# Up-projection blocks with three seven-product chunks in nine of eleven places, a two-bank wait at a block's head, and an earlier copy in the dilated heads

### What is the reference?

```python
D_MODEL, SEQ, DEPTH, D_FF, CONV_WIDTH = 2048, 256, 2, 5632, 3

def conv_ffn(h, w_up, conv_w, conv_b, w_down):
    u = h @ w_up                                   # (256, 2048) @ (2048, 11264)
    c = u.shape[-1]
    u = lax.conv_general_dilated(u, conv_w[:, None, :].astype(u.dtype), window_strides=(1,),
                                 padding=[(CONV_WIDTH - 1, 0)],
                                 dimension_numbers=('NWC', 'WIO', 'NWC'),
                                 feature_group_count=c) + conv_b
    gate, val = jnp.split(u, 2, axis=-1)
    return (jax.nn.silu(gate) * val) @ w_down      # (256, 5632) @ (5632, 2048)

def reference(x, ...):
    h = x
    for i in range(DEPTH):
        y = rmsnorm(h, ln_mix[i])
        if i % 2 == 0:
            h = h + diff_attention(y, ...)         # layer 0
        else:
            h = h + dilated_attention(y, ...)      # layer 1: y @ w_qkv (2048 x 12288), 8 heads, 3 groups
        h = h + conv_ffn(rmsnorm(h, ln_ffn[i]), f_w_up[i], f_conv_w[i], f_conv_b[i], f_w_down[i])
    return h
```

### What does the change do?

Blocks 1 to 9 of an up stage now use the order THREE, and blocks 0 and 10 use TWO. `combine` signals its first step, which reads the last of p1 and p6, with a semaphore of its own (`p6_out`). The head of the next block, and the head of the down stage, waits for this signal alone; it waits for the whole of `combine` only ahead of its first product into the upper two banks (`upper_free`). In the dilated heads VectorE's copy `b_take` moves from behind to ahead of the weight additions and the split issued at entry 3.

```diff
--- before.py
+++ after.py
@@ -67,7 +67,7 @@
          ("std", 7))
 MIXED = (4, 5, 6)
 PAIRS, HALVES = FB // 2, 2
-UP_ENTRIES = [THREE if t % 2 else TWO for t in range(FB // 4)]
+UP_ENTRIES = [THREE if 0 < t < FB // 4 - 1 else TWO for t in range(FB // 4)]
 
 
 def down_pass(plain, groups):
@@ -355,7 +355,7 @@
         hi_ready, lo_ready, used = sem("w_hi_ready"), sem("w_lo_ready"), sem("w_used")
         sum_ready = sem("w_sum_ready")
         mix_ready, mix_hi, mix_lo = sem("mix_ready"), sem("mix_hi"), sem("mix_lo")
-        p1_out, combined, u_summed = sem("p1_out"), sem("combined"), sem("u_summed")
+        p1_out, p6_out, combined, u_summed = sem("p1_out"), sem("p6_out"), sem("combined"), sem("u_summed")
         dve_chain = sem("dve_chain")
         warm_ready, piece_hi, piece_lo = sem("warm_ready"), sem("w_piece_hi"), sem("w_piece_lo")
 
@@ -1133,8 +1133,8 @@
                 p1, p6, p7, p5 = (psum[:, up_bank(layer, 1 - odd) + i, :] for i in range(4))
                 dve.wait_ge(p1_out, tg + 1)
                 chunk_used(dve, c)
-                chain.step(nc.vector.tensor_tensor(u[:, 1, :], p6, u[:, 0, :], ALU.add))
-                chain.settle()
+                nc.vector.tensor_tensor(u[:, 1, :], p6, u[:, 0, :], ALU.add).then_inc(p6_out, 1)
+                dve.wait_ge(p6_out, tg + 1)
                 chain.step(nc.vector.tensor_tensor(u[:, 2, :], p5, u[:, 1, :], ALU.subtract))
                 chain.settle()
                 nc.vector.tensor_tensor(u[:, 1, :], p7, u[:, 1, :], ALU.add)
@@ -1650,14 +1650,14 @@
                 for e in range(B_HEAD):
                     if e == 0 and is_turn(h, 0):
                         split_b(c + LEAD)
+                    if e == 3:
+                        b_take(c + e, h, odd)
                     if e + LEAD + 1 == B_ONES[0]:
                         b_add_weights(c + B_ONES[0], c + B_SUMS[0])
                     split_ahead(c, e)
                     for one, to in zip(B_ONES[1:], B_SUMS[1:]):
                         if e + LEAD + 3 == one:
                             b_add_weights(c + one, c + to)
-                    if e == 3:
-                        b_take(c + e, h, odd)
                     if is_turn(h, 0):
                         begin(2, G_MIX + KB, e)
                         if e == 0:
@@ -1921,10 +1921,12 @@
 
             SQUARE = ((0, 0, 1), (0, 1, 2), (1, 0, 0), (1, 1, 3))
 
-            def plain_square(c, x, own, start, stop, high_made, low_made):
+            def plain_square(c, x, own, start, stop, high_made, low_made, upper_free=None):
 
                 high_made()
                 for half, i, tile in SQUARE:
+                    if half == 1 and i == 0 and upper_free is not None:
+                        upper_free()
                     for m in range(M):
                         high(x[i], m, c, tile, psum[:, own + 2 * half + m, :], start and i == 0)
                 low_made()
@@ -1977,7 +1979,7 @@
                 low(mix[0], 0, c, 0, psum[:, other + 3, :], stop)
                 low(x[1], 1, c, 3, psum[:, own + 1, :]).then_inc(used, 1)
 
-            def up_entry_of(c, t, e, own, other):
+            def up_entry_of(c, t, tg, e, own, other):
 
                 def high_made():
                     pe.wait_ge(hi_ready, c + 1)
@@ -1986,9 +1988,12 @@
                     lo_made(pe, c)
 
                 what, j = UP_ENTRIES[t][e]
+                def upper_free():
+                    at_least(pe, combined, tg)
+
                 x = [xT[:, 2 * j + i, :, :] for i in range(2)]
                 if what == "std":
-                    plain_square(c, x, own, j == 0, 2 * j + 2 == KB, high_made, low_made)
+                    plain_square(c, x, own, j == 0, 2 * j + 2 == KB, high_made, low_made, upper_free if j == 0 else None)
                 else:
                     i = MIXED.index(j)
                     mix = [mixT[:, s, i, :, :] for s in range(4)]
@@ -2008,8 +2013,7 @@
 
             def up_block(layer, n, c, t):
                 tg, odd = UP_BLOCKS * layer + t, t % 2
-                if t > 0:
-                    pe.wait_ge(combined, tg)
+                at_least(pe, p6_out, tg)
                 for e, (what, j) in enumerate(UP_ENTRIES[t]):
                     if t == 0:
                         pe.wait_ge(xT_lo, KB * n + 2 * j + 2)
@@ -2021,7 +2025,7 @@
                             pe.wait_ge(gate_taps, tg)
                     if j == MIXED[0] and what == "sum" and t > 0:
                         pe.wait_ge(val_taps, tg)
-                    up_entry_of(c + e, t, e, up_bank(layer, odd), up_bank(layer, 1 - odd))
+                    up_entry_of(c + e, t, tg, e, up_bank(layer, odd), up_bank(layer, 1 - odd))
                     if t == 0:
                         begin(n, e)
                     elif e == 0:
@@ -2036,7 +2040,7 @@
                     if e == BLOCK_FIRST[h_block(e)]:
                         pe.wait_ge(xs_lo, splits[0] + h_block(e) + 1)
                     if e == 0:
-                        pe.wait_ge(combined, last)
+                        pe.wait_ge(p6_out, last)
                     if e == DOWN_END[0] + 1:
                         pe.wait_ge(down_combined, HALVES * layer + 1)
                     if layer == 0 and e == DOWN_END[1]:
@@ -2056,7 +2060,10 @@
                     elif e in DOWN_END:
                         end_square(c + e, x, own, down_quarter)
                     elif what == "std":
-                        plain_square(c + e, x, own, j == 0, False, high_made, low_made)
+                        def upper_free():
+                            pe.wait_ge(combined, last)
+
+                        plain_square(c + e, x, own, j == 0, False, high_made, low_made, upper_free if e == 0 else None)
                     else:
                         f = DOWN_FAST.index(e if what == "one" else e - 2)
                         begun = f == 0 or DOWN_ENTRIES[DOWN_FAST[f - 1]][1] != p
```

### Where does the old version spend its time?

One profiled execution on the slowest core, in us unless ns is written; L12 is line 12 of the kernel. 1 busy time (PEld: TensorE's weight loads), 2 busy tenths in 40 slices (PEclk: granted clock), 3 DMA queues, 4 the chain that ended last, 5 costly groups with the idle time before them and its releaser, 6 DMA issues.

```text
span 2503.0 us, 30597 instructions
## 1 busy us (share of the span) xinstructions
PE 2495.3 (100%) x11847; PEld 2093.8 (84%) x11847; DVE 2106.8 (84%) x2373; ACT 1422.0 (57%) x1535; POOL 28.9 (1%) x36
## 2 busy tenths in 40 slices
PE   9999999999999999999999999999999999999999
PEld 8988988888888888888888888888888888888887
DVE  6656666999999999998778888776699999999998
ACT  6545555655656566556545545544566665666654
POOL 1000000000000000000000000000000000000000
PEclk9999999999999999999999999999999999999999
DMA  8554554646455557576556666654465655645654
GB/s 282 185 159 159 185 194 137 233 152 235 168 195 193 190 187 245 169 227 192 157 162 188 187 202 182 187 168 152 141 231 172 221 183 170 217 168 202 238 173 161
DMA packets 362227, 472.28 MB, mean 189 GB/s; under 512 B 18997, under 2 KB 215813, under 8 KB 361968
## 3 DMA queue, kind: packets, MB, share of 16 engines
q1 hardware_dynamic: 360448, 465.64, 56.9%
q0 software_dynamic: 1408, 4.76, 0.6%
q10 hardware_dynamic: 240, 0.10, 0.0%
HBM read 468.31 MB, written 3.68 MB: 189 GB/s over the span
## 4 chain that ended last, share of the span: by engine, by line
PE 93%; DVE 3%; ACT 2%; issue 1%; DMA 1%; SPq 0%
PE psum L1907 41%; PE psum L1911 20%; PE psum L1793 8%; PE psum L1794 8%; PE psum L1800 8%; PE psum L2005 1%; DVE w_lo L1078 1%; PE psum L1918 1%; PE psum L1920 1%; PE psum L1919 1%; PE psum L2130 1%; DMA w_raw<-in_f_w_up 1%; PE psum L2094 0%; PE psum L2128 0%; PE psum L1749 0%
## 5 line engine op out<-in xcount | busy, mean ns | idle before, releaser
L1907 PE MATMUL psum<-w_hi,xT 128*128 128x512 f32 x4016 | 1000.4, 390 | 0.3 <-DVE phase L1141 0.3
L1907 PEld LDWEIGHTS psum<-w_hi,xT 128*128 128x128 f32 x4016 | 751.5, 188 | 155.6 <-DVE phase L1141 0.7
L632 ACT ACTIVATE w_hi<-w_raw 128x2048 fp32r<-128x2048 f32 (+1 forms) x342 | 618.7, 1816 | 365.2 <-PE psum L1911 267.6
L1078 DVE TENSOR_TENSOR w_lo<-w_raw,w_hi 128x2048 fp32r<-128x2048 f32 (+1 forms) x342 | 732.1, 2162 | 57.6 <-ACT w_hi L632 57.2
L1911 PE MATMUL psum<-w_lo,xT 128*128 128x512 f32 x2008 | 523.8, 389 | 0.1
L1911 PEld LDWEIGHTS psum<-w_lo,xT 128*128 128x128 f32 x2008 | 376.8, 188 | 79.1 <-DVE w_lo L1078 1.0
L1793 PE MATMUL psum<-w_hi,xT 128*128 128x512 f32 (+1 forms) x1008 | 362.0, 369 | 0.0
L1794 PE MATMUL psum<-w_hi,xT 128*128 128x512 f32 (+1 forms) x1008 | 355.9, 363 | 0.0
L1086 DVE TENSOR_TENSOR w_lo<-w_raw,w_hi 128x2048 fp32r<-128x2048 f32 (+1 forms) x118 | 255.9, 2180 | 54.8 <-ACT w_hi L643 54.5
L643 ACT ACTIVATE w_hi<-w_raw 128x2048 fp32r<-128x2048 f32 (+1 forms) x118 | 215.3, 1830 | 104.1 <-PE psum L1911 58.8
L1070 DVE TENSOR_TENSOR w_lo<-w_raw,w_hi 128x2048 fp32r<-128x2048 f32 (+1 forms) x98 | 188.7, 1941 | 59.5 <-ACT w_hi L621 59.0
(11 more groups left out here) (199 smaller groups left out, 1887.5 us busy)
## 6 DMA issues: line engine op xcount, KB each, us to landing
w_raw<-in_f_w_up SPq DMA_DIRECT2D x352, 512.0 KB, 4.9
w_raw<-in_f_w_down SPq DMA_DIRECT2D x176, 512.0 KB, 5.1
w_raw<-in_b_w_qkv SPq DMA_DIRECT2D x192, 256.0 KB, 4.0
w_raw<-in_a_w_qkv SPq DMA_DIRECT2D x94, 512.0 KB, 4.5
w_raw<-in_b_w_qkv SPq DMA_DIRECT2D x256, 128.0 KB, 2.6
w_raw<-in_a_w_o SPq DMA_DIRECT2D x16, 1024.0 KB, 5.0
w_raw<-in_b_w_qkv SPq DMA_DIRECT2D x32, 512.0 KB, 6.3
w_raw<-in_b_w_o SPq DMA_DIRECT2D x16, 1024.0 KB, 5.0
```

What stands on the lines that cost most here:

```text
L632: nc.scalar.activation(w_hi[:, slot, cols], w_raw[:, slot, cols], ACT.Copy).then_inc(hi_ready, 1)
L1078: nc.vector.tensor_tensor(w_lo[:, slot, cols], w_raw[:, slot, cols], w_hi[:, slot, cols], ALU.subtract).then_inc(lo_ready, 1)
L1907: pe.matmul(o, x[:, h, P * m:P * (m + 1)], hi, start=start and h == 0, stop=False)
```

### How fast was the old version?

| what | value |
|---|---|
| time, median of 3 runs | 2505.23 us (2504.09 to 2505.72) |
| the profiled execution's own time | 2504.78 us |
| its span | 2503.0 us |
| PE (TensorE matmul) busy | 2495.3 us, 100% |
| PEld (weight load) busy | 2093.8 us, 84% |
| DVE (VectorE) busy | 2106.8 us, 84% |
| ACT (ScalarE) busy | 1422.0 us, 57% |
| chain that ended last | PE 93%, DVE 3%, ACT 2%, issue 1%, DMA 1% |
| granted TensorE clock | full speed in all 40 slices |

### What did the forecast say?

TensorE was taken to bound the up stages, with VectorE close behind. Stalls of 12 us less savings of 5.4 and 1.1 us gave +5.5 us on 2505.2, or 2510.7 us; predicted 2510 us, range 2499 to 2517.

### Faster or slower?

The kernel needs nearly the same time, 0.41% more.

The changed kernel takes 2515.02 us (median of 6 runs, 2513.63 to 2517.59) against 2505.25 us (6 runs, 2504.09 to 2505.74): ratio 1.0041, 95% interval 1.0028 to 1.0054. It is slower, by about 10 us. The profiled execution took 2513.63 us, with a span of 2511.8 us (2503.0 before).

A forecast was written before the change was run, and what follows sets the result against it.

The forecast's parts named there:

- VectorE is busy 42.89 of 44.41 us in an odd block and 39.66 of 43.45 us in an even one: Up stages before the change, combine to combine: even blocks give back the VectorE lead that odd ones lose.
- Four more seven-product chunks in each layer save 5.4 us of TensorE: Up stages of two layers: each added chunk saves three matmuls, 0.68 us; 8 x 0.68 = 5.4 us on TensorE's chain.
- The earlier copy in the dilated heads takes away one wait of 1.1 us: Dilated heads: copying the dilated values ahead of the split can remove the one wait of 1.1 us.
- A late VectorE still needs 44.16 us for such a block: Odd up-stage block: VectorE without lead needs 44.41 - 0.25 = 44.16 us, 0.9 more than TensorE's 43.28.
- The lead is about half of 4.1 us, which leaves 6 us of stalls per layer: Up stage: nine blocks lose 8 us of VectorE's lead; half of 4.1 us estimated usable, leaving 6 us of stalls.
- Stalls of 12 us in all: Up stages of both layers: TensorE stalls of 6 us per layer, 12 us added in all.
- The head's shorter wait keeps the head out of it but makes VectorE no quicker: Block heads: waiting for two banks only keeps the head out of the stalls, without making VectorE quicker; no size given.
- Strongest way to the other side: the idle time vanishes and 2498.8 us result: Up stages: the idle 0.92 us shrinks, VectorE keeps up, 5.4 + 1.1 us come through; over 0.2% faster: chance 0.2.

### Why was the prediction right, and where its sum was low?

The forecast was slower, 2510 us with 2499 to 2517; measured were 2515.0 us against 2505.3. The main cause is the one that it named: **a THREE block costs VectorE 44.2 us per cycle, and TensorE only 43.3 us, and nine of them in a row use up VectorE's lead, so that TensorE loses 15.6 us in all, more than the 6 us that the change saves.** The lead is the time by which VectorE has a chunk ready before TensorE needs it. Of the 44.2 us, about 43.1 are work and about 1 is idle, a wait for a transfer into a ring slot that VectorE itself frees too late. Shortening only the load behind that wait, with all of VectorE's work left in, gave 2498.8 us; taking away only 0.73 us of the work per block, with the wait and all transfers left in, gave 2502.6 us; with the old alternation of blocks and the rest of the change kept the kernel took 2504.0 us.

Point by point:

- *VectorE is busy 42.89 of 44.41 us in an odd block and 39.66 of 43.45 us in an even one.* The odd block is right. The even window started 0.8 us early: from combine to combine it is 38.88 us of work in 42.64 us. This changes no term of the sum, and it makes the argument sounder: with 43.45 us the pair of blocks would have lasted longer than TensorE's 87.20 us, and with 42.64 us it fits into them.
- *Four more seven-product chunks in each layer save 5.4 us of TensorE.* Near: TensorE has 24 matmuls fewer, which at 0.227 us each are 5.4 us, and the blocks' lengths show 0.64 us for each chunk, 5.1 us in all. With the shortened load the changed kernel ran 6.6 us faster than the kernel before, about this saving and the copy's 1.1 us together.
- *The earlier copy in the dilated heads takes away one wait of 1.1 us.* Right: TensorE's wait of 1.07 us on the copy in the first head is no longer in the trace. The copy and the head's shorter wait together, with the old alternation, made the kernel 1.3 us faster (2504.0 against 2505.35 us), which the interval of the ratio, 0.9985 to 1.0004, does not tell from nothing.
- *A late VectorE still needs 44.16 us for such a block.* Right: combines in the changed kernel start 44.1 to 44.4 us apart in every block from 1 to 9 but one (45.4 us). The idle time does not shrink when the blocks follow each other: ahead of the last split of a THREE block it was 0.81 to 1.18 us in the alternation, with one of 1.67, and 0.91 to 1.18 us in the row of nine, with one of 2.27.
- *The lead is about half of 4.1 us, which leaves 6 us of stalls per layer.* Near, with a half that was a guess: TensorE ran through blocks 1 and 2 and lost 0.78 us in block 3, that is 3 x 0.88 less a lead of about 1.9 us. Blocks 3 to 9 lost 6.4 us in layer 0 and 7.2 us in layer 1, where one transfer took 5.92 us instead of 4.80 and left VectorE idle for 2.27 us instead of about 1.
- *Stalls of 12 us in all.* This term was too small by 3.6 us, most of the 5 us by which the forecast was low. Measured are 6.4 + 7.2 us in blocks 3 to 9 and another 1.1 + 0.9 us in the last block of each layer, where the late VectorE holds back the transposes at the down stage's head: 15.6 us. The forecast counted nothing for that last block. With 15.6 us the forecast's own sum gives 15.6 - 5.4 - 1.1 = 9.1 us, against 9.8 us in the median times and 8.8 us in the spans of the profiled executions.
- *The head's shorter wait keeps the head out of it but makes VectorE no quicker.* Right. With the table of blocks changed alone and the head waiting for the whole combine, the kernel took 2515.7 us: TensorE then waits 10.6 us in 16 heads and for no low part, and its blocks are 15.7 us too long, against 15.6 us with the shorter wait.
- *Strongest way to the other side: the idle time vanishes and 2498.8 us result.* It did not vanish by itself. When it was taken away by the shorter load the time was 2498.76 us. That the two figures agree so closely is luck in part: the shorter load also took traffic off the memory, and the 5.4 us of saving are 5.1.

How to read this from a profile of a kernel in which everything is "busy": TensorE showed 100% and VectorE 84% over the span, and TensorE waited for VectorE about 3 us in all. The sign lay in two places. VectorE was busy 42.9 of 44.4 us in one kind of block and 38.9 of 42.6 us in the other, so only the alternation kept it up. And its last idle microsecond in the dense kind ended with a conversion that had waited for a transfer, and not for TensorE, so it was no reserve.

### What carries over to other kernels?

Before work is moved from a bounding engine to the next one, add up the second engine's cycle for the densest stage alone, and count as work every idle time in it that ends with something other than the bounding engine's progress, such as a transfer whose slot that engine frees itself. A small surplus is harmless while a lead covers it: here 0.9 us a block was free for two blocks and cost about its full amount from the fourth on, while one light block after three dense ones was enough to fill the lead again. So dense stages are better mixed with light ones. Shortening a wait at one place does not help when a slower cycle of another engine sets the pace; the wait turns up elsewhere and the time stays.

### What did the runs show of the hardware?

A 128 x 2048 subtraction in float32 took VectorE 2.29 us and a 128 x 512 addition 0.69 us in every kernel here. The Trainium skill, "VectorE: DVE Perf Modes", section on the TRN2 errata, gives (N + 151) / 0.96 ns for a float32 addition of two tensors, 2.29 and 0.69 us for these sizes; the trace agrees.

Back-to-back matmuls of 512 columns with float32r weights started 0.227 us apart (16 in 3.63 us) at the full granted clock, 2.4 GHz, in all kernels. The Trainium skill, "TensorE: Matmul & The Clock Gate", section "Wait — 56ns, not 53.3ns?", states 215.7 ns for 512 columns when warm; these matmuls took 5% longer, and the measurement decides. No run here isolates why.

A load of 512 KB (a chunk has two) took 4.80 us in the chain of the changed kernel, and in another block of it the load at the same place took longer:

```profile
2086.22 5.92 DMA w_raw<-in_f_w_up
```

VectorE then sat idle for 2.27 us instead of 1.15, and that block's combine came 45.4 us after the one before it instead of some 44.2. With no lead left one late transfer goes straight into the time.
